# Prompt scores of a sparse-attention layer as three fp32r products of split queries and keys

## The chip, the cores and the metric

The kernel runs on one core of a Trainium2 chip. Its time is the device time of one execution in microseconds, and the number compared is the median of several runs. The engines are named as in the profile: PE is TensorE's matmul stream and PEld its weight loads, DVE is VectorE, ACT is ScalarE, POOL is GpSimd, and SP is SyncE, whose queue issues every DMA here.

## What is computed

One inference step of a decoder trunk of two layers, for a prompt of 512 tokens and 8 samples of one token. Layer 0 mixes a pooling branch with a matrix memory. Layer 1 is sparse attention with 16 query heads in 4 groups of 4; each group shares keys and values. The part that the change touches is layer 1's attention of the prompt, where two branches score the rotated queries against two sets of rotated keys (with 8 blocks of 64 in the prompt and 16 to be chosen, the selected branch sees all of them, so both branches are causal over 512 keys):

```python
o_s = sel_attend(q_rot, q_pos, idx, rows)      # keys of the selected branch
o_w = win_attend(q_rot, q_pos, kv_w, k_pos)    # keys of the window branch
# in both: s = einsum(q, k) * HEAD_DIM ** -0.5; p = masked_softmax(s, mask); o = einsum(p, v)
o = gate[..., 0:1] * o_c + gate[..., 1:2] * o_s + gate[..., 2:3] * o_w
```

All inputs and outputs are float32.

## The kernel before

All activations lie transposed in SBUF: 128 partitions by 16 blocks by 520 columns (512 prompt tokens and 8 samples). A projection is 16 weight blocks against those 520 columns in two halves of 260. Each product is made of fp32r halves: weights and activations are split into a high part (the value rounded to fp32r) and a low part (the rest), and three matmuls, high by high, high by low and low by high, are summed in PSUM (`project`, L442). ScalarE makes the high part of each weight tile (`split_hi`, L398; `split_half`, L406, half a tile), GpSimd the low part in four instructions (`split_lo`, L414).

Each engine runs its own program in the order in which the code is written, and waits on semaphores; nothing is scheduled at run time. Layer 1 loops over the four groups g. A group has 14 projection tiles j:

- j = 0 to 3 are the queries of the four heads. ScalarE copies the halves crosswise, VectorE multiplies by cosine and sine (L2311 to L2314), and the rotated queries stand in `qt`.
- j = 4 to 9 are keys and values of the three branches. Rotated keys (j = 6 and 8) stand in `kT[:, 0]` and `kT[:, 1]`. Their rows, and those of the values, are turned back by TensorE (`rows`, L1400), copied by ScalarE into `rs` and `vr` (L1815), and sent to HBM from there by SP (`row_out`, L1135). Meanwhile the samples' cached pages go through a ring of buffers.
- j = 10 to 13 are the gate projections of the four heads. They are cut into pieces that fill TensorE between the turns of the attention.

The attention of a group is a loop of 16 turns n, with head jj = n // 4 and query tile i = n % 4. In turn n TensorE transposes the probabilities of the turn (L1586), makes the scores of turn n + 1 (`scores`, L1513), a piece of a projection, the transposition of the combined rows of turn n - 1 (`back`, L1536), in even turns the sample's value products (`values`, L1547), and the products with the values (L1611, L1615, L1619). VectorE copies half of the transposed probabilities (L2424), adds the causal mask and takes the maxima of turn n + 1 (L2340 to L2343), weighs, brings back the turned rows of turn n - 1 (`backed`, L1960) and combines the branches (L2359 to L2361). ScalarE copies the other half of the transposed probabilities (L1875), makes the exponentials of turn n + 1 (L1863), and in some turns half a weight split (L406).

The scores of a turn are two plain fp32 matmuls, one a branch, of the query tile against i + 1 blocks of keys, into PSUM banks 0 and 1:

```python
for r in range(2):
    mm = M(PS[:, r, 0:(i + 1) * P], lhsT=qt[:, jj, i * P:(i + 1) * P],
           rhs=kT[:, r, 0:(i + 1) * P], start=True, stop=True)
```

On SP's queue the pages of the samples (L1126, L1121) and the rows stand in one order. `UNITS` puts units 32 to 39 at j = 11, and five `row_out` transfers behind them. Units 36 to 39 wait for the value products of turn 4.

Just ahead of the attention, at j = 9, VectorE makes the maximum and the probabilities of the samples (L2271 to L2285), TensorE takes these up at L1496, and turn 0's scores follow at once.

Of the kernel before, what the change touches and what calls it, by code (L numbers as in the profile page):

```python
# [14 lines left out]
F32 = mybir.dt.float32  # L15
# [6 lines left out]
P = 128  # L22
# [176 lines left out]
def trunk(nc, I, O):  # L199
    ctx = ExitStack()  # L200
    with ctx:
# [5 lines left out]


        XY = sb("xy", [P, KT, TA])
        WR = sb("w_raw", [P, 2, KT, P])  # L210
# [16 lines left out]

        def scratch(spec):

            at, out = 0, {}  # L230
            for name, shape in spec:
                n = int(np.prod(shape))
                v = SC[:, at:at + n]
# [11 lines left out]
        with nc.sbuf_tensor("quick_gap0", [P, Q_A], F32), nc.sbuf_tensor("quick_ab", [P, 4 * Q_N], F32R) as QA, \  # L245
                nc.sbuf_tensor("quick_gap1", [P, Q_B - Q_A - 4 * Q_N], F32), nc.sbuf_tensor("quick_c", [P, 2 * Q_N], F32R) as QB:
            pass
        SC = sb("scratch", [P, SC_LEN])
# [26 lines left out]
        GM0, GD = SC[0:4, GR0 + 4672:GR0 + 4680], SC[0:4, GR0 + 4680:GR0 + 4720]  # L275
        S1 = scratch([("c1", (C1_N,)), ("bg", (4,)), ("few", (1152,)), ("kT", (2, TA)),
                      ("vr", (2, NT * DH)), ("rs", (3, NT * DH)), ("r1", (TA,)), ("qr", (QPK, TA)), ("qt", (QPK, TA)),
                      ("pr", (4, 512)), ("pt", (2, 512)), ("kcb", (32,)), ("vcT", (QPK, NB)), ("sc", (16, NB)),
                      ("st", (8, 2)), ("gw", (48, NT)), ("kd", (6, NS)), ("zq", (264,)), ("qc", (32,)),
                      ("zs", (QPK, NS)), ("kv", (4, NPG, DH)), ("vw", (512,)), ("cst", (4, 16)),  # L280
                      ("on", (3, 32)), ("gdr", (8,)), ("dst", (12,)), ("pnb", (P,))])
        S1["pn"] = S1["pnb"].rearrange("p (a b) -> p a b", a=4)
# [12 lines left out]
        S1["kmr"], S1["kmT"] = keymeans[:, 0:P], keymeans[:, P:2 * P]  # L295
        S1["rd2"] = keymeans[0:NS].rearrange("p (a b) -> p a b", a=2)
        HRS, XSG = XR[:, 1], XR[:, 0, 0:KT * NS].rearrange("p (k b) -> p k b", b=NS)
        rowsq = row1 + D + P + 1024
# [895 lines left out]
        def _(pe):  # L1194
# [195 lines left out]
            for g in range(4):  # L1390
# [118 lines left out]
                def scores(n):  # L1509

                    jj, i = n // 4, n % 4
                    for r in range(2):
                        mm = M(PS[:, r, 0:(i + 1) * P], lhsT=qt[:, jj, i * P:(i + 1) * P],  # L1513
                               rhs=kT[:, r, 0:(i + 1) * P], start=True, stop=True)
                    mm.then_inc(S["at_s"], 1)
# [164 lines left out]
        def _(act):  # L1680
# [127 lines left out]
            for g in range(4):  # L1808
                def rows(x):
# [13 lines left out]
                for j in range(10):  # L1823
# [6 lines left out]
                    if 4 <= j < 8:  # L1830
                        keys(2 * (j - 4))
                        if j > 4:
                            rows(j - 5)
                        keys(2 * (j - 4) + 1)
                    if j == 9:

                        dst = S1["dst"]
# [20 lines left out]
                def expo(n):  # L1858
# [3 lines left out]
                    for r in range(2):  # L1862
                        ins = A(pr[:, 2 * (n % 2) + r, 0:L], PS[:, r, 0:L], ACT.Exp,  # L1863
                                bias=S1["st"][:, 4 + n % 2, r:r + 1], scale=SCALE,
# [7 lines left out]
                for n in range(16):  # L1872
# [6 lines left out]
                    if n < 15:  # L1879
                        expo(n + 1)  # L1880
                    if g == 3 and n == 15:
                        split_hi(act, own, Tile(A_BASE, 13, g, 14).ahead(2))
# [60 lines left out]
        def _(dve):  # L1943
# [281 lines left out]
            for g in range(4):  # L2225
# [12 lines left out]
                def other_half(c):  # L2238
# [4 lines left out]
                    step(ins)  # L2243

                def spread(ap):

                    return ap.rearrange("p (o b) -> p o b", o=1).broadcast_to([P, QPK, NS])

                for j in range(10):
# [8 lines left out]
                    if j == 8:  # L2258

                        dve.wait_ge(S["d_mean"], 2 * g + 2)  # L2260
                        fresh = PS[64:96, 6, 256:256 + P]
# [5 lines left out]
                        step(TS(dst[64:96, 7:8], dst[64:96, 6:7], -SCALE, None, ALU.mult))  # L2267
                    if j == 9:

                        dve.wait_ge(S["n_rows_or_new_keys"], 4 + g + 1)  # L2270
# [60 lines left out]


                dve.wait_ge(S["dec_or_probs_t"], 4 + g + 1)
                def maxima(n):
# [3 lines left out]
                    for r in range(2):  # L2338
                        blk = PS[:, r, i * P:(i + 1) * P]
                        ins = TT(blk, blk, c1[:, C1_NEG:C1_NEG + P], ALU.add)  # L2340
                    step(ins)
                    step(V.tensor_reduce(st[:, 2 + n % 2], PS[:, 0:2, 0:(i + 1) * P], AX, ALU.max))
                    TS(st[:, 4 + n % 2], st[:, 2 + n % 2], -SCALE, None, ALU.mult).then_inc(S["at_nm"], 1)  # L2343
# [76 lines left out]
                for n in range(16):  # L2420
# [100 lines left out]
```

## Time and profile before

| | us |
|---|---|
| median of 3 runs | 2135.3 (2135.09 to 2135.7) |
| span of the profiled execution | 2133.5 |
| PE busy in it | 2103.8 (99%) |
| DVE, ACT, POOL busy | 1107.6, 771.5, 618.7 |
| plain fp32 scores (L1513), 256 records | 80.0 as summed durations |

The profiled execution's own time is not listed apart from the runs; its span is 1.8 us below their median. A record of a matmul holds its latency, so summed durations count overlaps twice; what a matmul costs in a stream is the step from start to start. A plain fp32 matmul is two records in the trace. A row of the timeline merges records of one kind: its first number is the start, the second the time from the first start to the last end.

### The profile page before, as it was taken

How to read it: one execution, taken by the hardware profiler on the slowest of the kernel's cores; microseconds unless marked ns; L12 is line 12 of the kernel's file. 1: busy time of each engine (PE TensorE's matmuls, PEld its weight loads, DVE VectorE, ACT ScalarE, POOL GpSimd, SP SyncE). 2: the span in 40 equal slices, each digit the busy share in tenths (PEclk: the TensorE clock that was granted, in tenths of full speed). 3: DMA queues.
4: the chain of work that ended last, by engine and by line, in shares of the span. 5: the costliest groups of instructions: out<-in, count | busy, mean ns of one | idle time of the engine just before them, and what ended most of it. 6: DMA issues, size and time to landing. Idle time of an engine off the chain costs nothing.

```text
span 2133.5 us, 43258 instructions
## 1 busy us (share of the span) xinstructions
PE 2103.8 (99%) x17683; PEld 1999.6 (94%) x17683; DVE 1107.6 (52%) x2036; ACT 771.5 (36%) x1091; POOL 618.7 (29%) x472
## 2 busy tenths in 40 slices
PE   7999999999999999999999999999999999999998
PEld 7999999989999899998998998999999998999998
DVE  6422325235152369885246532664337642568886
ACT  5311123233232353463234322442234422346554
POOL 2444443424434240004330243214331242212000
PEclk9999999999999999999999999999999999999999
DMA  7333555637447334556554345353545246342344
GB/s 257 97 86 103 157 154 119 201 109 188 144 107 215 109 95 140 145 139 199 147 134 113 98 109 150 99 144 81 153 115 138 81 116 167 90 135 71 108 126 135
DMA packets 455914, 281.43 MB, mean 132 GB/s; under 512 B 19640, under 2 KB 446200, under 8 KB 454419
## 3 DMA queue, kind: packets, MB, share of 16 engines
q1 hardware_dynamic: 455723, 278.73, 47.2%
q8 instruction: 139, 2.28, 0.5%
q14 instruction: 52, 0.43, 0.1%
HBM read 249.87 MB, written 45.99 MB: 139 GB/s over the span
## 4 chain that ended last, share of the span: by engine, by line
PE 92%; DVE 5%; ACT 1%; issue 1%; DMA 0%; SPq 0%; DVEq 0%; ACTq 0%
PE ps L442 61%; PE ps L670 11%; PE ps L1513 3%; PE ps L1611 2%; PE ps L1586 2%; PE ps L1615 2%; PE ps L1412 1%; PE ps L1547 1%; PE ps L1338 1%; PE ps L1437 1%; PE ps L1282 1%; DVE h_lo L536 1%; DVE h_lo L552 1%; PE ps L1265 1%; PE ps L1347 1%
## 5 line engine op out<-in xcount | busy, mean ns | idle before, releaser
L414 POOL TENSOR_TENSOR w_lo<-w_raw,w_hi 128x512 fp32r<-128x512 f32 (+1 forms) x468 | 618.5, 1354 | 1333.5 <-ACT w_hi L398 995.6
L442 PE MATMUL ps<-h_hi,w_hi 128*128 128x260 f32 x3840 | 802.4, 290 | 5.5 <-DVE h_lo L552 5.4
L442 PE MATMUL ps<-h_hi,w_lo 128*128 128x260 f32 x3840 | 774.1, 283 | 0.0
L442 PE MATMUL ps<-h_lo,w_hi 128*128 128x260 f32 x3840 | 772.4, 283 | 0.0
L442 PEld LDWEIGHTS ps<-h_hi,w_hi 128*128 128x128 f32 x3840 | 596.4, 189 | 29.3 <-issue 17.0
L442 PEld LDWEIGHTS ps<-h_hi,w_lo 128*128 128x128 f32 x3840 | 592.2, 189 | 0.0
L442 PEld LDWEIGHTS ps<-h_lo,w_hi 128*128 128x128 f32 x3840 | 591.2, 188 | 0.0
L398 ACT ACTIVATE w_hi<-w_raw 128x2048 fp32r<-128x2048 f32 x108 | 205.9, 1907 | 534.4 <-PE ps L442 515.4
L520 DVE TENSOR_TENSOR scratch<-ps,rstd 128x520 f32<-128x520 f32 x48 | 33.6, 700 | 266.1 <-PE ps L442 265.5
L1863 ACT ACTIVATE scratch<-ps,scratch 128x128 f32<-128x128 f32 (+3 forms) x128 | 66.4, 524 | 126.2 <-DVE scratch L2343 125.8
L670 PE MATMUL ps<-h_hi,w_hi 128*128 128x260 f32 x384 | 108.5, 282 | 0.2 <-issue 0.2
L670 PE MATMUL ps<-h_lo,w_hi 128*128 128x260 f32 x384 | 108.4, 282 | 0.0
L670 PE MATMUL ps<-h_hi,w_lo 128*128 128x260 f32 x384 | 108.3, 282 | 0.0
L1850 ACT ACTIVATE rstd<-ps 64x520 f32<-64x520 f32 x24 | 14.5, 603 | 207.2 <-PE ps L442 207.2
L1513 PE MATMUL ps<-scratch 128*128 128x128 f32 (+3 forms) x256 | 80.0, 435 | 0.0
L670 PEld LDWEIGHTS ps<-h_hi,w_hi 128*128 128x128 f32 x384 | 72.3, 188 | 0.5 <-issue 0.3
L670 PEld LDWEIGHTS ps<-h_lo,w_hi 128*128 128x128 f32 x384 | 72.3, 188 | 0.0
L670 PEld LDWEIGHTS ps<-h_hi,w_lo 128*128 128x128 f32 x384 | 72.2, 188 | 0.0
L670 PE MATMUL ps<-quick_ab,w_hi 128*128 128x260 f32 x384 | 70.2, 284 | 0.6 <-DVE w_lo L624 0.6
L2310 DVE TENSOR_TENSOR scratch<-ps,scratch 128x520 f32<-128x520 f32 x16 | 11.2, 700 | 113.8 <-ACT rstd L1851 113.8
L2228 DVE COPY scratch<-ps 128x512 f32<-128x512 f32 x32 | 22.1, 691 | 80.8 <-PE ps L1412 75.4
L597 ACT ACTIVATE w_hi<-w_unsplit 128x1024 fp32r<-128x1024 f32 x36 | 38.0, 1061 | 66.2 <-DVE w_unsplit L606 59.2
(412 smaller groups left out, 2685.0 us busy)
## 6 DMA issues: line engine op xcount, KB each, us to landing
w_raw<-in_w_in SPq DMA_DIRECT2D x113, 1024.0 KB, 5.8
w_raw<-in_w_out SPq DMA_DIRECT2D x48, 512.0 KB, 5.4
scratch<-in_cache_kv_sel SPq DMA_DIRECT2D x256, 64.0 KB, 1.9
scratch<-in_cache_kv_win SPq DMA_DIRECT2D x128, 128.0 KB, 2.5
scratch<-in_cache_kv_cmp SPq DMA_DIRECT2D x256, 64.0 KB, 2.0
out_kvw_s<-in_cache_kv_win SPq DMA_DIRECT2D x24, 512.0 KB
x_scratch<-xy SPq DMA_DIRECT2D x2, 4160.0 KB, 14.4
x_res<-x_scratch SPq DMA_DIRECT2D x32, 260.0 KB, 2.8
```

The source lines that it names most:

```text
L398: nc.scalar.activation(WH[:, t.w, :, n], WR[:, t.p, :, n], ACT.Copy).then_inc(S["w_hi"], 1); own.done("w_hi")
L414: ins = nc.gpsimd.tensor_tensor(WL[:, t.w, k:k + 4, 0:n], WR[:, t.p, k:k + 4, 0:n], WH[:, t.w, k:k + 4, 0:n].bitcast(F32), ALU.subtract)
L442: mm = nc.tensor.matmul(PS[0:m, bank + c, 0:HALF], lhsT=w[:, t.w, k, 0:m], rhs=h[:, k, c * HALF:(c + 1) * HALF], start=(at == 0 and x == 0 ...
L520: ins = nc.vector.tensor_tensor(halves(out), ps2(t), halves(RS[:]), ALU.mult)
L597: nc.scalar.activation(WH[:, a, k], of, ACT.Copy).then_inc(S["q_hi"], 1)
L670: mm = nc.tensor.matmul(PS[:, bank, 0:HALF], lhsT=w[:, a, kk], rhs=h[:, y], start=(x in (0, 1, 3) and y == 0 and z == 0), stop=(y == 7 and ...
L1513: mm = M(PS[:, r, 0:(i + 1) * P], lhsT=qt[:, jj, i * P:(i + 1) * P], rhs=kT[:, r, 0:(i + 1) * P], start=True, stop=True)
L1586: mm = T(PS[:, 4 + r, s * P:(s + 1) * P], pr[:, 2 * (n % 2) + r, s * P:(s + 1) * P], ident)
L1611: M(PS[:, to, 0:P], lhsT=pt[:, 0, s * P:(s + 1) * P], rhs=vr[:, 0, s * P:(s + 1) * P], start=(s == 0), stop=(s == i))
L1615: M(PS[:, to, P:2 * P], lhsT=pt[:, 1, s * P:(s + 1) * P], rhs=vr[:, 1, s * P:(s + 1) * P], start=False, stop=(s == i), skip_group_check=True)
L1863: ins = A(pr[:, 2 * (n % 2) + r, 0:L], PS[:, r, 0:L], ACT.Exp, bias=S1["st"][:, 4 + n % 2, r:r + 1], scale=SCALE, accum_out=S1["st"][:, n ...
L2228: CP(pt[:, 1], PS[:, 7, :]).then_inc(S["d_kb"], 1); own.done("d_kb")
```

## The change

The scores are made of split operands. The high part of a head's rotated queries goes to a buffer of its own as fp32r, and the low part replaces the queries in `qt`; the same is done for both keys, with the low part in `kT`. A score is then three fp32r matmuls. In the first query tile of each head (i = 0) both branches go side by side into bank 0 by one matmul of 256 columns, and the readers of that tile follow.

High parts are copies on ScalarE (`query_hi` and two lines at j = 9), low parts subtractions on VectorE (`lo`). There are six of each per group: queries of heads 0 and 1 (copied at j = 4 and 5, subtracted at j = 8), two keys (copied at j = 9; the first subtracted at j = 9, the second after it), and queries of heads 2 and 3 (in turns 5 and 9). The high parts of heads 2 and 3 lie in `rs[:, 0]` and `rs[:, 1]`, so their copies wait for the group's row transfers. SP's program and GpSimd's are the same in both kernels.

```diff
+        QLO, KLO = S1R["qt"], S1R["kT"]
+        QHI = [XYR[:, 14, 0:TP], XYR[:, 15, 0:TP], S1R["rs"][:, 0], S1R["rs"][:, 1]]
+
+        def key_hi(g):
+
+            if g < 3:
+                return XYR[:, 12:14]
+            return S1R["c1"][:, C1_COS:C1_COS + 2 * TA].rearrange("p (a b) -> p a b", b=TA)
...
                     jj, i = n // 4, n % 4
-                    for r in range(2):
-                        mm = M(PS[:, r, 0:(i + 1) * P], lhsT=qt[:, jj, i * P:(i + 1) * P],
-                               rhs=kT[:, r, 0:(i + 1) * P], start=True, stop=True)
+                    if n in (0, 8, 12):
+                        pe.wait_ge(S["score_lo"], 6 * g + {0: 4, 8: 5, 12: 6}[n])
+                    q, L = slice(i * P, (i + 1) * P), (i + 1) * P
+                    khi = key_hi(g)
+                    for r in range(2 if i else 1):
+                        ks = (khi[:, r, 0:L], KLO[:, r, 0:L]) if i else (khi[:, :, 0:P], KLO[:, :, 0:P])
+                        to = PS[:, r, 0:L] if i else PS[:, 0, 0:2 * P].rearrange("p (a b) -> p a b", b=P)
+                        for x, (a, b) in enumerate(((QHI[jj], ks[0]), (QHI[jj], ks[1]), (QLO[:, jj], ks[0]))):
+                            mm = M(to, lhsT=a[:, q], rhs=b, start=(x == 0), stop=(x == 2))
                     mm.then_inc(S["at_s"], 1)
...
+                def query_hi(jj):
+
+                    if jj == 0 and g == 0:
+                        act.wait_ge(S["x_saved"], 32)
+                    if jj >= 2:
+                        act.wait_ge(S["row_out"], 80 * g + 80)
+                        act.wait_ge(S["row_first"], 16 * g + 16)
+                    else:
+                        act.wait_ge(S["ws_in_or_rotated"], 4 + 6 * g + jj + 1)
+                    A(QHI[jj], qt[:, jj, 0:TP], ACT.Copy).then_inc(S["score_hi"], 1); own.done("score_hi")
...
+                    if j in (4, 5):
+                        query_hi(j - 4)
                     if j == 9:
+                        act.wait_ge(S["ws_in_or_rotated"], 4 + 6 * g + 6)
+                        for r in range(2):
+                            A(key_hi(g)[:, r, 0:TP], kT[:, r, 0:TP], ACT.Copy).then_inc(S["score_hi"], 1)
+                            own.done("score_hi")
...
                     if n < 15:
                         expo(n + 1)
+                    if n in (5, 9):
+                        query_hi((n + 3) // 4)
...
+                def lo(c):
+
+                    dve.wait_ge(S["score_hi"], 6 * g + c + 1)
+                    if c in (2, 3):
+                        dve.wait_ge(S["a_rowT"], 6 * g + (3, 5)[c - 2])
+                        out, of, hi = KLO[:, c - 2, 0:TP], kT[:, c - 2, 0:TP], key_hi(g)[:, c - 2, 0:TP]
+                    else:
+                        jj = c if c < 2 else c - 2
+                        out, of, hi = QLO[:, jj, 0:TP], qt[:, jj, 0:TP], QHI[jj]
+                    TT(out, of, hi.bitcast(F32), ALU.subtract).then_inc(S["score_lo"], 1); own.done("score_lo")
...
                     if j == 8:
 
+                        lo(0)
+                        lo(1)
...
                     if j == 9:
+                        lo(2)
...
+                lo(3)
                 dve.wait_ge(S["dec_or_probs_t"], 4 + g + 1)
...
                     weight(n)
+                    if n in (5, 9):
+                        lo(4 + (n - 5) // 4)
```

On ScalarE in turns 5 and 6 of a group (`at_nm` is the maxima, `at_T` the transposed probabilities), before and then after:

```order
L1875 ACTIVATE scratch<-ps 128x256 [waits at_T]
L1863 ACTIVATE scratch<-ps,scratch 128x384 [waits at_nm,at_pta]
L1863 ACTIVATE scratch<-ps,scratch 128x384
L406 ACTIVATE w_hi<-w_raw 128x1024 [waits at_exp]
L1875 ACTIVATE scratch<-ps 128x384 [waits at_T,w_hi]
L1863 ACTIVATE scratch<-ps,scratch 128x512 [waits at_nm,at_pta]
```

```order
L1911 ACTIVATE scratch<-ps 128x256 [waits at_T]
L1899 ACTIVATE scratch<-ps,scratch 128x384 [waits at_nm,at_pta]
L1899 ACTIVATE scratch<-ps,scratch 128x384
L1845 ACTIVATE scratch_rounded<-scratch 128x512 [waits row_first,row_out,at_exp]
L419 ACTIVATE w_hi<-w_raw 128x1024 [waits score_hi]
L1911 ACTIVATE scratch<-ps 128x384 [waits at_T,w_hi]
```

The copy of the queries of head 2 (L1845) now stands between the exponentials and the half weight split, with a wait for the row transfers.

On VectorE at the end of j = 8 and in j = 9 (L2326 and L2378 prepare the new keys' products, L2271 and L2323 take the maximum with them), before and then after:

```order
L2316 COPY scratch<-scratch 128x8 [waits ws_in_or_rotated]
L2326 TENSOR_TENSOR scratch<-scratch 128x64 [waits a_src]
L2326 TENSOR_TENSOR scratch<-scratch 128x64
L2271 TENSOR_TENSOR scratch<-scratch,ps 128x1 [waits n_rows_or_new_keys,d_prod]
L2272 TENSOR_SCALAR scratch<-scratch 128x1 [waits dve_step]
```

```order
L2368 COPY scratch<-scratch 128x8 [waits ws_in_or_rotated]
L2378 TENSOR_TENSOR scratch<-scratch 128x64 [waits a_src]
L2378 TENSOR_TENSOR scratch<-scratch 128x64
L2292 TENSOR_TENSOR scratch_rounded<-scratch,xy_rounded 128x512 [waits a_rowT,score_hi,d_prod]
L2323 TENSOR_TENSOR scratch<-scratch,ps 128x1 [waits n_rows_or_new_keys,score_lo]
L2324 TENSOR_SCALAR scratch<-scratch 128x1 [waits dve_step]
```

The subtraction of the first key (L2292) has come ahead of the maximum; the second one stands likewise between the last small copy of j = 9 and the mask of turn 0.

## Rows read from the trace of the kernel before

**Rows 1.** The page, part 4: shares of the chain that ended last.

```profile
PE 92%; DVE 5%; ACT 1%; issue 1%; DMA 0%; SPq 0%; DVEq 0%; ACTq 0%
```

**Rows 2.** Timeline of PE, group 1, scores of four widths; start, duration, engine, line.

```profile
1378.50 0.61 PE L1513 MATMUL ps<-scratch 128*128 128x128 f32 x4
...
1381.99 1.03 PE L1513 MATMUL ps<-scratch 128*128 128x256 f32 x4
...
1388.18 1.46 PE L1513 MATMUL ps<-scratch 128*128 128x384 f32 x4
...
1394.94 1.88 PE L1513 MATMUL ps<-scratch 128*128 128x512 f32 x4
```

**Rows 3.** Timeline of PE in a projection: pairs of fp32r matmuls of 260 columns.

```profile
1206.53 0.40 PE L442 MATMUL ps<-h_lo,w_hi 128*128 128x260 f32 x2
1206.77 0.40 PE L442 MATMUL ps<-h_hi,w_lo 128*128 128x260 f32 x2
```

**Rows 4.** Timeline of SP's queue, group 1: page loads, then the last row transfers.

```profile
1387.19 9.27 SPq L1126 DMA_DIRECT2D scratch<-in_cache_kv_sel  x16
...
1398.13 1.72 SPq L1135 DMA_DIRECT2D out_kvw_p<-scratch  x2
```

**Rows 5.** Timeline of ACT, turns 5 and 6 of group 1.

```profile
1393.27 1.06 ACT L406 ACTIVATE w_hi<-w_raw 128x1024 fp32r<-128x1024 f32 x1
...
1400.76 0.20 ACT L1863 ACTIVATION_READ_ACCUMULATOR scratch<-ps,scratch 128x1 f32 x1
```

**Rows 6.** Timeline of PE, group 1: value products, turn 6's transposition back, turn 7's transposes.

```profile
1385.96 1.08 PE L1547 MATMUL ps<-scratch 128*32 128x128 f32 x32
...
1400.26 0.27 PE L1536 MATMUL ps<-c_common,scratch 128*128 128x128 f32 x1
...
1403.14 1.04 PE L1586 MATMUL ps<-c_common,scratch 128*128 128x128 f32 x8
```

**Rows 7.** Line L1135 alone, last two row transfers of group 1: issue to landing.

```profile
DMA to landing us min/median/max: 3.8/3.9/4.1
```

**Rows 8.** Timeline of DVE, turns 5 and 6 of group 1; idle before, and what ended it.

```profile
1393.44 0.29 DVE L1960 TENSOR_SCALAR xy<-ps 128x128 f32<-128x128 f32 x1 [1.42 <-PE ps L1536]
1394.56 0.35 DVE L2359 TENSOR_SCALAR scratch<-ps,scratch 128x128 f32<-128x128 f32 x1 [0.83 <-PE ps L1619]
...
1395.65 0.56 DVE L2424 COPY scratch<-ps 128x384 f32<-128x384 f32 x1
1397.28 0.50 DVE L2340 TENSOR_TENSOR ps<-ps,scratch 128x128 f32<-128x128 f32 x2 [1.07 <-PE ps L1513]
```

**Rows 9.** Timeline of DVE, group 1, j = 9.

```profile
1347.75 0.16 DVE L2271 TENSOR_TENSOR scratch<-scratch,ps 128x1 f32<-128x1 f32 x1 [0.65 <-PE ps L1455]
...
1351.92 0.35 DVE L2285 TENSOR_SCALAR scratch<-scratch 128x256 f32<-128x256 f32 x1
...
1353.04 0.17 DVE L2303 COPY scratch<-x_res 128x8 f32<-128x8 f32 x1
```

**Rows 10.** Timeline of POOL over the same stretch.

```profile
1343.23 5.03 POOL L414 TENSOR_TENSOR w_lo<-w_raw,w_hi 128x512 fp32r<-128x512 f32 x4 [9.05 <-ACT w_hi L398]
1354.15 5.01 POOL L414 TENSOR_TENSOR w_lo<-w_raw,w_hi 128x512 fp32r<-128x512 f32 x4 [5.89 <-ACT w_hi L398]
```

**Rows 11.** Line L2314, a VectorE sum of two SBUF operands: ns, min/median/max.

```profile
L2314 DVE TENSOR_TENSOR scratch<-scratch,rstd x24: 699/1826/1836, 988.2 to 1829.1; 128x520 f32<-128x520 f32 x24
```

**Rows 12.** Timeline of PE, group 1, from the key rows to turn 0's scores.

```profile
1352.33 0.43 PE L1496 MATMUL ps<-c_common,scratch 128*128 128x64 f32 x2
...
1354.32 0.71 PE L1513 MATMUL ps<-scratch 128*128 128x128 f32 x4
```

**Rows 13.** Stretches at layer 0's output: busy time of each engine, granted clock, DMA.

```profile
785.00:790.00 5.00, 1.86 (x14) 1.72 (x13) 4.79 (x7) 1.27 (x2) 1.21 (x1) 0.95 0.44 119
790.00:793.00 3.00, 3.00 (x16) 3.00 (x15) 2.76 (x4) 0.00 (x0) 0.00 (x0) 0.51 1.04 324
793.00:797.00 4.00, 4.00 (x35) 4.00 (x34) 3.93 (x3) 2.45 (x2) 0.00 (x0) 1.00 0.02 8
```

More of the change, by code:

```diff
@@ L206, in sem @@
             return ctx.enter_context(nc.semaphore(name))
+        with nc.sbuf_tensor("xy_rounded", [P, KT, TA], F32R) as XYR:
+            pass
         XY = sb("xy", [P, KT, TA])
@@ L226, in trunk, with scratch @@
         FINAL = sb("final_rows", [P, 2 * KT * TA])
-        def scratch(spec):
+        def scratch(spec, of=None):
             at, out = 0, {}
@@ L232, in scratch @@
                 n = int(np.prod(shape))
-                v = SC[:, at:at + n]
+                v = (SC if of is None else of)[:, at:at + n]
                 if len(shape) == 2:
@@ L246, in trunk @@
                 nc.sbuf_tensor("quick_gap1", [P, Q_B - Q_A - 4 * Q_N], F32), nc.sbuf_tensor("quick_c", [P, 2 * Q_N], F32R) as QB:
+            pass
+        with nc.sbuf_tensor("scratch_rounded", [P, SC_LEN], F32R) as SCR:
             pass
@@ L275, in trunk @@
         GM0, GD = SC[0:4, GR0 + 4672:GR0 + 4680], SC[0:4, GR0 + 4680:GR0 + 4720]
-        S1 = scratch([("c1", (C1_N,)), ("bg", (4,)), ("few", (1152,)), ("kT", (2, TA)),
+        S1_SPEC = [("c1", (C1_N,)), ("bg", (4,)), ("few", (1152,)), ("kT", (2, TA)),
                       ("vr", (2, NT * DH)), ("rs", (3, NT * DH)), ("r1", (TA,)), ("qr", (QPK, TA)), ("qt", (QPK, TA)),
@@ L280, in trunk @@
                       ("zs", (QPK, NS)), ("kv", (4, NPG, DH)), ("vw", (512,)), ("cst", (4, 16)),
-                      ("on", (3, 32)), ("gdr", (8,)), ("dst", (12,)), ("pnb", (P,))])
+                      ("on", (3, 32)), ("gdr", (8,)), ("dst", (12,)), ("pnb", (P,))]
+        S1, S1R = scratch(S1_SPEC), scratch(S1_SPEC, SCR)
         S1["pn"] = S1["pnb"].rearrange("p (a b) -> p a b", a=4)
@@ L1862, in expo @@
                     for r in range(2):
-                        ins = A(pr[:, 2 * (n % 2) + r, 0:L], PS[:, r, 0:L], ACT.Exp,
+                        ins = A(pr[:, 2 * (n % 2) + r, 0:L], PS[:, r, 0:L] if n % 4 else PS[:, 0, r * P:(r + 1) * P], ACT.Exp,
                                 bias=S1["st"][:, 4 + n % 2, r:r + 1], scale=SCALE,
@@ L2338, in maxima @@
                     for r in range(2):
-                        blk = PS[:, r, i * P:(i + 1) * P]
+                        blk = PS[:, r, i * P:(i + 1) * P] if i else PS[:, 0, r * P:(r + 1) * P]
                         ins = TT(blk, blk, c1[:, C1_NEG:C1_NEG + P], ALU.add)
                     step(ins)
-                    step(V.tensor_reduce(st[:, 2 + n % 2], PS[:, 0:2, 0:(i + 1) * P], AX, ALU.max))
+                    step(V.tensor_reduce(st[:, 2 + n % 2], PS[:, 0:2, 0:(i + 1) * P] if i else
+                                         PS[:, 0, 0:2 * P].rearrange("p (a b) -> p a b", b=P), AX, ALU.max))
                     TS(st[:, 4 + n % 2], st[:, 2 + n % 2], -SCALE, None, ALU.mult).then_inc(S["at_nm"], 1)
```

## The prediction

> **What bounds the kernel now.** I read the chain of work that ended last first. 92% of it is TensorE [rows 1], so a microsecond taken from TensorE, or one it must wait, moves the end, as long as nothing else becomes late. Next I read TensorE's timeline in layer 1's attention, where the prompt scores stand. It gives the price of the old scores. Then I read, around the same turns, who is how early: ScalarE, VectorE and the DMA queue of SyncE. The change puts new waits on the first two. Times below are those of head group 1; the other three groups repeat them.
>
> I write turn n for pass n of the 16 in a group (head n // 4, query tile n % 4).
>
> **What the change takes off TensorE.** A plain fp32 score is two passes in the trace. Four passes (both branches) start to finish in 0.61, 1.03, 1.46 and 1.88 us for 128, 256, 384 and 512 columns [rows 2]; the last pass trails by its latency, so the steps are 0.112, 0.216, 0.32 and 0.43 us a pass, or 0.45, 0.87, 1.29 and 1.72 us a turn. The four add up to 4.33 us, and 16 heads make 69.3 us.
>
> The new form is three fp32r matmuls. The trace has fp32r at 260 columns only: pairs start 0.24 us apart, 0.12 us each [rows 3]. So 256 columns cost 0.118 us. For 384 and 512 columns the cost lies between the same rate scaled (0.177, 0.236) and one column per half pass of fp32 (0.162, 0.216: four passes of fp32 take 4 times as long as one of fp32r). I take the lower pair, since the fixed part of the 260-column step hides better behind a longer stream. A turn then costs 3 x 0.118, 6 x 0.118, 6 x 0.162 and 6 x 0.216, which is 0.35, 0.71, 0.97 and 1.30 us, together 3.33 us, or 53.3 us for 16 heads (56.6 at the upper pair). **Saved: 16.0 us, 4.0 per group** (3.2 to 4.1). All of it is on TensorE's path.
>
> **What it adds elsewhere.** Per group there are six copies of 512 columns on ScalarE, about 0.6 us each (a copy of 1024 takes 1.06 [rows 5]), and six subtractions on VectorE, 0.70 us for 520 columns undisturbed [rows 11]. The splits of heads 0 and 1 and the two copies of the keys fall where both engines wait for projections: no charge. If that cover were gone, they would cost 0.6 to 0.7 us apiece. The wait for the saved x in group 0 is on a transfer of layer 0's end and long over. Four places are left.
>
> *(a) The copy for head 2 in turn 5.* It goes into the buffer that holds rows on their way out, so ScalarE now waits there until all five row transfers of the group have landed. Those stand late in SyncE's queue. SyncE waits for the value products of turn 4, which end at 1385.96 + 1.08 = 1387.04 [rows 6]. It then issues 16 page loads until 1396.46, and only behind them the row transfers, until 1399.85 [rows 4]. The last issues take 3.8 to 4.1 us to land [rows 7]: about 1403.0. ScalarE would be at the new copy at 1393.27, behind the exponentials of turn 6, where now the half split begins [rows 5]. **It waits some 9.7 us**, and behind it on its queue stand the half split of the next weights, the copy of turn 6's transposed probabilities and the exponentials of turn 7. VectorE stops too: its subtraction needs the copy, and behind it stand the bring-back of turn 4, the combine of turn 5, and all of turn 6.
>
> TensorE meets this at the transpose of the combined rows of turn 5, at 1400.26 before [rows 6]; less the savings of two score turns (0.32 and 0.42) it would be there at 1399.5. Now: landed 1403.0, copy to 1403.65, subtraction to 1404.4, bring-back 0.3 (0.29 [rows 8]), combine 1.09 [rows 8], so 1405.85. That is 6.35 us of idle TensorE. After it VectorE does the copy of turn 6 (0.56 [rows 8]) and the maxima of turn 7; from their start to the end of the exponentials of turn 7 takes 1400.96 - 1397.28 = 3.7 us [rows 5, 8]. So those end at 1410.1, while the transposes of turn 7 would have begun at 1403.14 [rows 6] less 0.74, at 1402.4. The loss is 7.7 us in group 1. In groups 0 and 3 the landing comes 0.3 to 0.7 us sooner after the value products, so **7.4 us per group** (6.9 to 8.0). Head 3's copy in turn 9 waits for the same counts, by then reached.
>
> *(b) The first subtraction of keys.* It stands on VectorE ahead of the maximum for the new keys, which began at 1347.75 after 0.65 us of waiting [rows 9]: almost room for 0.70 us. But GpSimd splits weights from 1343.23 to 1348.26 [rows 10], and a VectorE sum of two SBUF operands of that size mostly takes 1.83 instead of 0.70 us [rows 11]; the long ones start beside GpSimd's split, and it ends 0.57 us after the GpSimd instruction that it met (1.83 less a quarter of 5.03). So it ends at 1348.83, and the maximum is 1.1 us late. That chain had no slack: its last row ends at 1351.92 + 0.35 = 1352.27 and TensorE takes it up at 1352.33 [rows 9, 12]. TensorE waits 1.1 us.
>
> The Trainium skill, "SBUF — State Buffer", SBUF: two separate sides, says that the two engines share one port pair as an exclusive lock, held for a whole instruction, with the loser fully blocked. By that rule the subtraction is held as in the rows; without it the sum would be 2.4 us per group less, which is rival 1 below.
>
> *(c) The second subtraction of keys.* Scores of turn 0 wait for it. Undisturbed it would follow the small copy that ended at 1353.04 + 0.17 [rows 9] and be done at 1353.95, before the scores at 1354.32 [rows 12]. But (b) moves it by 1.1 us, into GpSimd's next split, which starts at 1354.15 [rows 10]. The small copy and the subtraction then each meet a GpSimd instruction of 1.25 us; scores start between 1356.2 and 1357.3. I take 1356.7 for both (b) and (c): **2.4 us per group** (0.1 to 3.0). One more wait, in turn 2, where VectorE's copy stands ahead of the maxima, costs 0.1.
>
> *(d) The clock.* Before, TensorE was idle for 3.14 of 5 us; then the granted clock stood at its lower level, 1.2 GHz, for some 3.5 us, with 16 matmuls in 3 us against 35 in 4 us at 2.4 GHz [rows 13]. An idle of 6.35 us should do the same. From the wait to turn 7 TensorE has 2.9 us of work, and a wait of 1.3 us absorbs a part: **0.8 us per group** (0 to 2.2).
>
> The Trainium skill, "TensorE: Matmul & The Clock Gate", part 1, says the throttled state is the default and activity releases it; by that rule (d) is not zero.
>
> **The sum.** Per group -4.0 + 7.4 + 2.4 + 0.1 + 0.8 = +6.7 us; four groups make +27 us. The profiled execution has a span of 2133.5 us, and the median of the runs, 2135.3 us, lies 1.8 us above it; the same 1.8 us should lie around the new one. So 2135.3 + 27 = **2162 us**, slower. At the lower ends (0.1, 0.1, 6.9, 0, -4.1) it is +12, or 2147; at the upper ends (3.0, 0.1, 8.0, 2.2, -3.2) +40, or 2175.
>
> **The rivals.**
>
> Rival 1: the copy waits as in (a), but VectorE's key subtractions slip between GpSimd's instructions and the clock holds. -4.0 + 7.4 + 0.2 = +3.6 per group, 2150 us. For it: undisturbed the subtraction nearly fits the gap of 0.65 us. Against it: the median of 24 rows at 1.83 us [rows 11].
>
> Rival 2, faster: the row transfers are in time, so the copy in turn 5 waits for nothing, and only (b) and (c) are paid. -4.0 + 2.5 = -1.5 per group, 2129 us; without (b) and (c) 2120 us. This decides at a landing before about 1396.6: ScalarE's copy, VectorE's subtraction, bring-back and combine take 2.9 us and must end by 1399.5. For it: SyncE issues nothing else in between than those 16 loads. Against it: its order is the same in both kernels, the loads alone run to 1396.46, and the wait asks for all five transfers.
>
> Rival 3: the change is not what it says on TensorE; fp32r at 384 and 512 columns costs a full fp32 pass (0.32, 0.43). Then nothing is saved: 3 x 0.118 + 6 x 0.118 + 6 x 0.32 + 6 x 0.43 = 5.6 us a head against 4.33, +5 us per group instead of -4, near 2198 us. Against it: at 260 columns fp32r takes 0.12 where fp32 takes 0.216 at 256.
>
> **How the numbers follow.** Forecast 60% (2155 to 2176); rival 1, with all between it and the forecast, 22%; rival 2 7%; rival 3 3%; longer clock loss or a second wait in the turns after, above 2178, 8%. The range 2146 to 2178 takes the forecast and rival 1. A measurement of this kernel tells 0.2% (about 4 us) from no change. Faster 0.06, same 0.02, slower 0.92; the same comes from rival 2 with a later landing.
>
> **What would show it.** On TensorE's timeline, scores of 3 or 6 matmuls with steps near 0.118, 0.162 and 0.216 us. On ScalarE, a gap of about 10 us before the second query copy, four times, ended by a DMA. On TensorE, four idle stretches near 6 us that end with VectorE's combine, and a granted clock below 1 behind them. VectorE's first key subtraction at about 1.7 us, and TensorE late by 1 us at the products after the key rows. If the gaps on ScalarE are missing, or the landing comes earlier after turn 4's value products than 16 us, (a) is wrong and the time falls towards rival 2.

## The result and the profile after

The changed kernel takes 2163.1 us (median of 4 runs, 2162.03 to 2165.21) against 2135.5 us in the runs beside it (2135.09 to 2136.71): ratio 1.0131, 95% interval 1.0117 to 1.0144. It is 27.6 us slower. Its profiled execution has a span of 2160.2 us, 26.7 us more than before. Lines have moved: L455 is what was L442, L1533 the scores, L1555 `back`, L1605 the transposes, L1899 the exponentials, L2415 the last step of the combine.

The page first: the chain that ended last. It answers to [rows 1].

```profile
PE 84%; DVE 9%; issue 3%; ACT 2%; SPq 1%; DMA 0%; DVEq 0%; ACTq 0%
```

TensorE had 92% of it. VectorE's share has grown by 4 points, and "issue" by 2 points; some 20 us are 1% of the span. So the new time is not in more matmul work; TensorE waits. The largest waits of TensorE in layer 1 (waiter, its line, what it waited for; us in total, times, longest) say where:

```profile
PE ps L1555 <- DVE scratch L2415: 20.9, 4, 6.1
PE ps L1509 <- DVE scratch L2337: 4.0, 4, 1.2
PE ps L1533 <- DVE scratch_rounded L2292: 3.3, 4, 1.6
```

Each comes four times, once a group. The first is the stall in the attention, the other two the late start ahead of it. The waits of ScalarE over the same stretch show who caused the first:

```profile
ACT scratch_rounded L1845 <- issue: 36.5, 4, 9.9
```

Now turn 5 of group 1 on the timeline, SP's queue, ACT, DVE and PE one after the other. It answers to [rows 4 to 6, 8].

```profile
1394.06 8.26 SPq L1139 DMA_DIRECT2D scratch<-in_cache_kv_sel  x16
...
1403.99 1.67 SPq L1148 DMA_DIRECT2D out_kvw_p<-scratch  x2
...
1399.64 0.20 ACT L1899 ACTIVATION_READ_ACCUMULATOR scratch<-ps,scratch 128x1 f32 x1
1408.50 0.63 ACT L1845 ACTIVATE scratch_rounded<-scratch 128x512 fp32r<-128x512 f32 x1 [8.66 <-issue]
...
1415.39 0.20 ACT L1899 ACTIVATION_READ_ACCUMULATOR scratch<-ps,scratch 128x1 f32 x1
...
1409.23 0.69 DVE L2292 TENSOR_TENSOR scratch_rounded<-scratch,scratch_rounded 128x512 fp32r<-128x512 f32 x1 [10.33 <-ACT scratch_rounded L1845]
...
1411.06 0.29 DVE L2415 TENSOR_TENSOR scratch<-scratch,ps 128x128 f32<-128x128 f32 x1
...
1392.84 1.08 PE L1566 MATMUL ps<-scratch 128*32 128x128 f32 x32
...
1401.49 0.48 PE L1533 MATMUL ps<-xy_rounded 128*128 128x512 f32 x1
1401.81 0.40 PE L1533 MATMUL ps<-scratch_rounded,xy_rounded 128*128 128x512 f32 x1
1402.05 0.40 PE L1533 MATMUL ps<-xy_rounded,scratch_rounded 128*128 128x512 f32 x1
...
1411.40 0.35 PE L1555 MATMUL ps<-c_common,scratch 128*128 128x128 f32 x1 [4.65 <-DVE scratch L2415]
1411.68 1.94 PE L1566 MATMUL ps<-scratch 128*32 128x128 f32 x32
...
1416.07 1.06 PE L1605 MATMUL ps<-c_common,scratch 128*128 128x128 f32 x8
```

Read it backwards. TensorE is idle for 4.65 us at L1555, until VectorE's combine has ended. VectorE has been idle for 10.33 us, until ScalarE's copy. ScalarE has been idle for 8.66 us, and no engine released it: the last row transfers were issued by 1405.66, and the copy starts 2.84 us later. What releases it is a landing. SP's row transfers of that stretch (length of an issue in ns, first and last start; then issue to landing):

```profile
L1148 SPq DMA_DIRECT2D out_kvw_p<-scratch x2: 781/816/850, 1404.0 to 1404.8; - x2
...
DMA to landing us min/median/max: 3.3/3.6/3.6
```

The last one was issued at 1404.8 and landed 3.6 us later, at 1408.4; the copy starts at 1408.50.

Behind the stall, 32 value products take 1.94 us; before they took 1.08 [rows 6]. The stretches around it show why (the columns are those of [rows 13]: busy time of PE, PEld, DVE, ACT and POOL, the granted clock, the DMA engines' busy share and GB/s):

```profile
1405.50:1411.40 5.90, 1.25 (x11) 1.04 (x10) 1.99 (x6) 2.18 (x3) 1.10 (x1) 1.00 0.40 120
1411.40:1415.00 3.60, 3.60 (x40) 2.98 (x41) 3.43 (x7) 0.86 (x3) 3.60 (x4) 0.53 0.02 5
1415.00:1418.00 3.00, 2.98 (x26) 2.82 (x26) 2.56 (x8) 1.19 (x3) 0.26 (x1) 1.00 0.53 154
```

After 4.65 of 5.9 us without a matmul the granted clock stands near its lower level, 1.2 GHz, over the next 3.6 us, and TensorE works all of that time at half speed.

The late start, at j = 9 of group 1, on POOL, DVE and PE. It answers to [rows 9, 10, 12].

```profile
1349.18 5.03 POOL L427 TENSOR_TENSOR w_lo<-w_raw,w_hi 128x512 fp32r<-128x512 f32 x4 [8.14 <-ACT w_hi L411]
1360.09 5.48 POOL L427 TENSOR_TENSOR w_lo<-w_raw,w_hi 128x512 fp32r<-128x512 f32 x4 [5.88 <-ACT w_hi L411]
...
1349.33 1.17 DVE L2368 COPY scratch<-scratch 128x8 f32<-128x8 f32 x1
1350.53 2.52 DVE L2378 TENSOR_TENSOR scratch<-scratch 128x64 f32<-128x64 f32 x2
1353.09 1.67 DVE L2292 TENSOR_TENSOR scratch_rounded<-scratch,xy_rounded 128x512 fp32r<-128x512 f32 x1
...
1360.09 0.17 DVE L2355 COPY scratch<-x_res 128x8 f32<-128x8 f32 x1
1360.29 1.66 DVE L2292 TENSOR_TENSOR scratch_rounded<-scratch,xy_rounded 128x512 fp32r<-128x512 f32 x1
...
1359.38 0.43 PE L1509 MATMUL ps<-c_common,scratch 128*128 128x64 f32 x2 [0.95 <-DVE scratch L2337]
...
1362.01 0.39 PE L1533 MATMUL ps<-xy_rounded 128*128 128x256 f32 x1 [0.57 <-DVE scratch_rounded L2292]
```

Both subtractions run beside a split of GpSimd and take 1.67 and 1.66 us. The small copy ahead of the second one (L2355) takes 0.17 us here; in group 3 it meets the split too and takes 1.10.

A compact measure serves for all kernels below: on TensorE's timeline, from the start of turn 0's scores to that of turn 15's (the stall lies within), and from turn 15's to the next group's turn 0 (the late start lies within). In us:

| kernel | turn 0 to 15, groups 0 to 3 | turn 15 to next 0, into groups 1 to 3 |
|---|---|---|
| before | 93.85, 93.47, 93.46, 93.47 | 149.75, 149.73, 149.75 |
| after | 97.51, 97.46, 98.31, 99.22 | 151.27, 151.27, 152.45 |
| e1 rows first | 90.80, 90.84, 90.82, 90.88 | 151.28, 151.27, 152.47 |
| e2 key early | 98.01, 98.61, 98.24, 99.03 | 149.52, 149.52, 152.43 |
| e3 both | 90.91, 90.94, 90.92, 90.91 | 149.52, 149.49, 152.42 |
| e6 turn later | 96.18, 94.89, 94.79, 93.61 | 151.22, 151.27, 152.47 |
| e10 split waits | 90.90, 90.91, 90.91, 90.88 | 149.52, 149.52, 149.74 |

### The profile page after: what moved, and what is told of

Its sections match the earlier page's. It is cut to its first block, busy times and chain, and to the rows that moved or that the text cites. A ratio compares the mean times of both kernels' runs of the same rounds, so it can differ in the third digit from the quotient of the medians.

```text
span 2160.2 us, 43510 instructions
## 1 busy us (share of the span) xinstructions
PE 2101.1 (97%) x17763; PEld 2013.9 (93%) x17763; DVE 1151.3 (53%) x2060; ACT 787.3 (36%) x1115; POOL 624.5 (29%) x472
## 4 chain that ended last, share of the span: by engine, by line
PE 84%; DVE 9%; issue 3%; ACT 2%; SPq 1%; DMA 0%; DVEq 0%; ACTq 0%
PE ps L455 56%; PE ps L683 11%; PE ps L1533 2%; PE ps L1630 2%; PE ps L1605 1%; PE ps L1425 1%; PE ps L1634 1%; PE ps L1566 1%; PE ps L1351 1%; PE ps L1450 1%; PE ps L1295 1%; SPq L1139 1%; DVE h_lo L549 1%; DVE scratch_rounded L2292 1%; DVE h_lo L565 1%
## 5 line engine op out<-in xcount | busy, mean ns | idle before, releaser
L455 PE MATMUL ps<-h_hi,w_hi 128*128 128x260 f32 x3840 | 788.0, 286 | 5.5 <-DVE h_lo L565 5.4
L455 PE MATMUL ps<-h_hi,w_lo 128*128 128x260 f32 x3840 | 774.3, 283 | 0.0
L455 PE MATMUL ps<-h_lo,w_hi 128*128 128x260 f32 x3840 | 772.9, 283 | 0.0
L455 PEld LDWEIGHTS ps<-h_hi,w_hi 128*128 128x128 f32 x3840 | 595.3, 189 | 18.0 <-issue 9.3
L455 PEld LDWEIGHTS ps<-h_hi,w_lo 128*128 128x128 f32 x3840 | 592.6, 189 | 0.0
L455 PEld LDWEIGHTS ps<-h_lo,w_hi 128*128 128x128 f32 x3840 | 591.9, 189 | 0.0
L1899 ACT ACTIVATE scratch<-ps,scratch 128x128 f32<-128x128 f32 (+3 forms) x128 | 66.4, 523 | 120.9 <-DVE scratch L2397 120.5
L683 PE MATMUL ps<-h_hi,w_hi 128*128 128x260 f32 x384 | 108.5, 282 | 0.2 <-issue 0.2
L1886 ACT ACTIVATE rstd<-ps 64x520 f32<-64x520 f32 x24 | 14.5, 603 | 207.2 <-PE ps L455 207.2
L683 PEld LDWEIGHTS ps<-quick_ab,w_hi 128*128 128x128 f32 x384 | 59.0, 188 | 0.8 <-DVE w_lo L637 0.8
```

What stands on the lines that cost most here:

```text
L455: mm = nc.tensor.matmul(PS[0:m, bank + c, 0:HALF], lhsT=w[:, t.w, k, 0:m], rhs=h[:, k, c * HALF:(c + 1) * HALF], start=(at == 0 and x == 0 ...
L683: mm = nc.tensor.matmul(PS[:, bank, 0:HALF], lhsT=w[:, a, kk], rhs=h[:, y], start=(x in (0, 1, 3) and y == 0 and z == 0), stop=(y == 7 and ...
L1899: ins = A(pr[:, 2 * (n % 2) + r, 0:L], PS[:, r, 0:L] if n % 4 else PS[:, 0, r * P:(r + 1) * P], ACT.Exp, bias=S1["st"][:, 4 + n % 2, r:r + ...
```

## The experiments

The theory: the scores themselves are cheaper, and the loss is two waits, one for the landing of the row transfers and one for subtractions that GpSimd's split holds up. The runs take these apart.

**e1, row transfers first.** The five transfers of a group are issued ahead of the page loads of j = 11 (left out between the two pieces below); nothing else differs from the changed kernel.

```diff
+                    if j == 11:
+                        sp.wait_ge(S["a_row"], 6 * g + 6)
+                        for x in (1, 2, 3, 4, 5):
+                            row_out(g, x)
...
-                    if j == 11:
-                        sp.wait_ge(S["a_row"], 6 * g + 6)
-                        for x in (1, 2, 3, 4, 5):
-                            row_out(g, x)
```

> The changed kernel with one edit on SyncE's queue: at j = 11 the five row transfers stand ahead of the page loads of units 32 to 39 and no longer behind them. Theory (the copy of head 2's queries waits for the landing of the rows): ScalarE's gap before that copy goes from 8.7 to 9.9 us to under 0.5, TensorE's four waits for the combine (20.9 us) go, the low clock behind them too, and 2163 falls by 7.3 us a group, 29 us, to about 2134. Rival (ScalarE and VectorE are overloaded by the added copies and subtractions in turn 5, whatever the rows do): the gap stays with another releaser and the time stays above 2155.

Measured: 2131.99 us (2130.46 to 2134.24), ratio to before 0.9984, 95% interval 0.9975 to 0.9994. All four stalls are gone and turn 0 to 15 takes 90.8 us. The order of one queue was worth 31.1 us. TensorE's waits that are left are those of the late start, unchanged:

```profile
PE ps L1509 <- DVE scratch L2337: 4.0, 4, 1.2
PE ps L1533 <- DVE scratch_rounded L2292: 3.3, 4, 1.6
```

**e5, the control.** The same edit in the kernel before, without the split scores.

> The kernel before, with one edit: the five row transfers of a group are issued ahead of the page loads of j = 11, as in e1. The split scores are not in it. Theory: in the kernel before nothing in the attention waits for the landing of the rows, so their place on SyncE's queue is worth nothing there: 2135 us, within 2 us. Rival: the old order itself costs time (late pages, late row buffers), and e1's gain is partly that of a better queue, not of a removed wait: 2131 us or less.

Measured: 2136.02 us (2134.29 to 2136.63), ratio 1.0, interval 0.9991 to 1.001. The new order of the queue gives nothing by itself; e1's gain is the wait that the change had put on it.

**e6, the copy one turn later.** In the changed kernel, the copy and the subtraction of head 2 stand in turn 6.

```diff
-                    if n in (5, 9):
+                    if n in (6, 9):
```

(on ScalarE and on VectorE alike)

> The changed kernel with one edit: the copy and the subtraction for head 2 stand in turn 6 instead of turn 5; SyncE's queue is as in the changed kernel. Theory (the loss is the landing of the rows against the copy's place): in turn 6 ScalarE is at the copy some 7 us later, the landing is about 2 us away, and turn 8's scores wait about 1 to 2 us. Of the 7.3 us per group some 1 to 2 are left, 2137 to 2140 us, against 2132 in e1. Rival (the wait costs the same wherever it stands, since ScalarE and VectorE still stop behind it in the middle of the attention): 2155 us or more.

Measured: 2150.46 us (2148.84 to 2151.75), ratio 1.007, interval 1.0053 to 1.0087. This lies between the two expected figures and meets neither. The copy did wait for 2.25 us, as expected, but it was not turn 8's scores that were late. First DVE, then PE, then the stretches around it:

```profile
1408.97 0.69 DVE L2292 TENSOR_TENSOR scratch_rounded<-scratch,scratch_rounded 128x512 fp32r<-128x512 f32 x1 [4.12 <-ACT scratch_rounded L1845]
1409.70 0.29 DVE L1998 TENSOR_SCALAR xy<-ps 128x128 f32<-128x128 f32 x1
1410.02 0.29 DVE L2506 TENSOR_TENSOR rstd<-rstd,ps 128x128 f32<-128x128 f32 x1
...
1410.45 1.19 PE L1605 MATMUL ps<-c_common,scratch 128*128 128x128 f32 x8 [2.43 <-DVE rstd L2506]
```

```profile
1407.90:1410.45 2.55, 0.12 (x2) 0.03 (x1) 1.37 (x4) 0.63 (x1) 0.00 (x0) 1.00 1.19 311
1410.45:1413.00 2.55, 2.54 (x16) 2.55 (x17) 2.08 (x6) 0.60 (x1) 0.00 (x0) 0.66 1.22 290
1413.00:1415.00 2.00, 2.00 (x12) 2.00 (x12) 0.98 (x5) 1.25 (x5) 0.00 (x0) 0.58 0.40 95
```

Behind the subtraction stands the bring-back of the sample's values (L2506), and turn 7's transposes wait for it: 2.43 us idle here, 10.8 us in four groups. Behind the idle time the low clock comes again in groups 0 to 2 (idle 3.64, 2.43 and 2.21 us); in group 3, after 2.53 us, it does not, and there turn 0 to 15 is shortest. So the loss does depend on the copy's place against the landing (18.5 us above e1, where the changed kernel is 31.1 above), but the expectation had left out who stands next on VectorE's queue, and the clock.

**e2, the first key earlier.** In groups 0 to 2 the first key's copy and subtraction move from j = 9 to j = 8 (in group 3 its buffer is not free yet).

```diff
+                    if j == 8 and g < 3:
+                        act.wait_ge(S["ws_in_or_rotated"], 4 + 6 * g + 5)
+                        A(key_hi(g)[:, 0, 0:TP], kT[:, 0, 0:TP], ACT.Copy).then_inc(S["score_hi"], 1)
...
                     if j == 8:
+                        if g < 3:
+                            lo(2)
...
                     if j == 9:
-                        lo(2)
+                        if g == 3:
+                            lo(2)
```

> The changed kernel with one edit: in groups 0 to 2 the first key's copy and subtraction stand at j = 8 and no longer at j = 9 (group 3 as it was, its buffer is not free sooner). Theory (VectorE's subtraction is held by GpSimd's split and delays a chain without slack, and the second subtraction behind it): the late start of turn 0, 1.9 us a group by the distance from the group before, goes in groups 1 and 2 and as much in group 0: 5 to 7 us off, about 2157. Rival (that late start comes from the scores themselves or from the second subtraction alone): no more than 1 us off, 2162 to 2164.

Measured: 2158.31 us (2156.81 to 2160.13), ratio 1.0111, interval 1.0094 to 1.0128: 4.8 us less than the changed kernel, a little under the 5 to 7 expected. The distance from turn 15 to turn 0 returns to 149.52 us into groups 1 and 2, and stays at 152.43 into group 3.

**e3, both edits.**

> Both edits, of e1 and e2, in one kernel. If the two waits are all that the change lost, the effects add: 2163 - 29 - 6 = about 2128, which is what the scores save (some 12 us by their steps in the trace after, less the late start of group 3) against 2135.5 before, so faster than both kernels by 0.2 to 0.5% or more. Rival (something else of the change costs as well, the six copies and subtractions or a new wait later in the group): 2133 or above.

Measured: 2126.7 us (2126.29 to 2127.52), ratio 0.996, interval 0.9946 to 0.9975. The two edits add up (31.1 + 4.8 = 35.9; measured 36.4), so the two losses are separate.

**e10, GpSimd waits instead.** e2 moves the subtraction and so doesn't tell a lack of room in j = 9 from a hold by GpSimd. e10 is e1 with VectorE and ScalarE as in the changed kernel; only GpSimd's split of the weights of j = 10 waits until the first key subtraction is done. (e8 had the same wait at j = 11, where the split begins only after that subtraction. The subtraction still took 1.67 us, so e8 did not test the theory, and it missed the forecast: 2134.36 us, 2131.29 to 2138.94. TensorE's wait for the second subtraction rose from 3.3 to 5.6 us in its four groups, since in groups 0 and 1 too the small copy ahead of that met the split (1.30 us in group 1). e9, the same wait on top of e3, gave 2127.26 us, 2127.14 to 2127.5, which is e3's time and not the 2124 expected: its wait acted on nothing either.)

```diff
-            with pool.Fori(0, (O1_BASE + 2 - A_BASE) // 2) as i:
-                for j in range(2):
-                    split_lo(pool, Tile(A_BASE, j, i, 2))
+            with pool.Fori(0, 4) as g:
+                for j in range(14):
+                    if j == 10:
+                        pool.wait_ge(S["score_lo"], 6 * g + 3)
+                    split_lo(pool, Tile(A_BASE, j, g, 14))
+            for n in range(A_BASE + 56, O1_BASE + 2):
+                split_lo(pool, Tile(n, 0))
```

The loop is written by groups to place the wait; e8 has the same loop and gained nothing by it.

> e1 (row transfers first, no stall in turn 5) with one more edit, on GpSimd: in each group the split of the weights of j = 11, which runs in j = 9, waits until the first key subtraction is done. VectorE's and ScalarE's programs and orders are those of the changed kernel. In e1 the late start of the attention is left: TensorE waits 4.0 us at the products after the key rows and 3.3 us at turn 0's scores, summed over four groups. Theory (VectorE's subtractions and the small operations ahead of them are held by GpSimd's split): the first subtraction takes 0.7 instead of 1.67 us and the operations ahead of it shorten too, both waits of TensorE shrink to under 0.3 us a group, the distance from turn 15 to the next turn 0 returns to 149.5 us (151.3 in e1): 6 to 8 us less than e1's 2132, 2124 to 2126 us. Rival (there is no room for the subtractions in j = 9, whatever GpSimd does): the distance stays at 151 us or more, 2131 to 2133 us.

> e3_both (row transfers first; key 0 split at j = 8 in groups 0 to 2) with the same wait on GpSimd. In groups 0 to 2 the wait is already reached when GpSimd comes to it; it acts in group 3, where e3 left a wait of 1.2 and one of 1.6 us on TensorE. Theory (held by the split): these two go, 2.5 us less than e3's 2126.7, 2124 us. Rival (no room in group 3, whatever GpSimd does): 2127 us.

> As e8 (e1 and a wait of GpSimd for the first key subtraction), but the wait now stands at the split of the weights of j = 10. In e8 it stood at j = 11, whose split begins at 1352.94, after the first subtraction (1345.94 to 1347.61) is over, so e8 did not touch the split that runs beside it from 1342.03 to 1347.07. Theory (VectorE's subtractions and the small operations ahead of them are held by GpSimd's split): the first subtraction takes 0.7 instead of 1.67 us, the copy of 8 columns ahead of it 0.17 instead of 1.17, TensorE's wait at the products after the key rows (4.1 us in four groups) shrinks to under 0.3 us a group, the second subtraction then ends before the split of j = 11 can hold it, and the distance from turn 15 to the next turn 0 returns to about 149.5 us (151.3 and 152.5 in e1): 2124 to 2127 us. Rival (there is no room for the subtractions in j = 9, whatever GpSimd does): the distance stays at 151 us or more, 2131 to 2135 us.

Measured for e10: 2124.83 us (2124.05 to 2125.12), ratio 0.9948, interval 0.9932 to 0.9965. Its j = 9 in group 1, POOL and DVE:

```profile
1341.82 5.03 POOL L427 TENSOR_TENSOR w_lo<-w_raw,w_hi 128x512 fp32r<-128x512 f32 x4 [10.30 <-DVE scratch_rounded L2296]
...
1339.81 0.17 DVE L2372 COPY scratch<-scratch 128x8 f32<-128x8 f32 x1
1340.02 0.36 DVE L2382 TENSOR_TENSOR scratch<-scratch 128x64 f32<-128x64 f32 x2
1340.97 0.69 DVE L2296 TENSOR_TENSOR scratch_rounded<-scratch,xy_rounded 128x512 fp32r<-128x512 f32 x1 [0.59 <-DVE scratch L2382]
1344.17 0.16 DVE L2327 TENSOR_TENSOR scratch<-scratch,ps 128x1 f32<-128x1 f32 x1 [2.50 <-PE ps L1468]
```

The same three operations that took 1.17, 2.52 and 1.67 us in the changed kernel take 0.17, 0.36 and 0.69, and VectorE then has 2.50 us to spare. There was room; the hold took it. The late start is gone: TensorE has neither of its two waits in any of the four groups.

**e11, e3 with that wait at j = 10.**

> As e9 (e3_both and a wait of GpSimd for the first key subtraction), with the wait at the split of j = 10 instead of j = 11. In groups 0 to 2 the key is subtracted at j = 8 and the wait should be reached when GpSimd comes to it; it acts in group 3, where e3 left a wait of 1.2 and one of 1.6 us on TensorE. Theory (held by the split): these two go, the distance into group 3 returns from 152.4 to 149.5 us, 2124 us. Rival (no room in group 3, whatever GpSimd does): 2127 us.

Measured: 2124.29 us (2123.51 to 2124.32), ratio 0.9944, interval 0.9927 to 0.9961. With GpSimd's wait, moving the key earlier (e3's second edit) adds nothing that can be told. These two are the best versions: 11 us ahead of the kernel before, 38 us ahead of the change as it was made.

**e4, the waits alone.** The changed kernel with all its copies, subtractions and waits, but its scores are two plain fp32 matmuls again, made out of the low parts, so its scores leave out the high parts. The readers of the first query tile go back to two banks with it.

```diff
...
-                    for r in range(2 if i else 1):
...
-                        for x, (a, b) in enumerate(((QHI[jj], ks[0]), (QHI[jj], ks[1]), (QLO[:, jj], ks[0]))):
-                            mm = M(to, lhsT=a[:, q], rhs=b, start=(x == 0), stop=(x == 2))
+                    for r in range(2):
+                        mm = M(PS[:, r, 0:(i + 1) * P], lhsT=QLO[:, jj, i * P:(i + 1) * P].bitcast(F32),
+                               rhs=KLO[:, r, 0:(i + 1) * P].bitcast(F32), start=True, stop=True)
```

> The changed kernel with its copies, subtractions and waits, but with the scores made as before by two plain fp32 matmuls a turn (out of the low parts, so this kernel's scores leave out the high parts). It prices the new scores alone, as the difference to the changed kernel. By the steps from turn to turn in the trace after (0.08, 0.15, 0.24 and 0.32 us saved for the four query tiles, 3.1 us a group) the time is 2163 + 12 = 2175. By the working of the prediction (4.0 us a group) it is 2179. Rival (TensorE's saving was lost in waits and reaches nothing): 2163.

Measured: 2176.39 us (2173.04 to 2177.63), ratio 1.0188, interval 1.0171 to 1.0205: 13.3 us more than the changed kernel, where 12 was expected. This is not the price of the scores alone. TensorE's wait for the second subtraction comes to 5.6 us in it and 3.3 in the changed kernel, and its times are spread over 4.6 us. So it shows that the saving reaches the end, and its size only roughly.

**e7, the first tile's branches apart.** e3 with six matmuls of 128 columns in place of three of 256 where i = 0.

> e3_both with one part of the change undone: the scores of the first query tile are again one matmul a branch, of 128 columns into banks 0 and 1, six fp32r matmuls in place of three of 256 columns, and their readers are those of before. Theory: a short fp32r matmul has a floor at its weight load, so 128 columns cost nearly what 256 cost (0.11 to 0.12 us): 16 turns with 0.33 to 0.35 us more, 2132 us. Rival: the cost goes by columns (0.06 us), six cost what three do, and joining the branches bought nothing: 2127 us.

Measured: 2132.49 us (2130.73 to 2133.73), ratio 0.9984, interval 0.9975 to 0.9994: 5.8 us more than e3, 0.36 us a head. PE's timeline has the steps:

```profile
1399.76 0.31 PE L1533 MATMUL ps<-xy_rounded,scratch_rounded 128*128 128x128 f32 x1
1399.90 0.27 PE L1533 MATMUL ps<-scratch_rounded 128*128 128x128 f32 x1
1400.02 0.39 PE L1533 MATMUL ps<-xy_rounded,scratch_rounded 128*128 128x128 f32 x2
1400.24 0.28 PE L1533 MATMUL ps<-scratch_rounded 128*128 128x128 f32 x1
```

Some 0.11 us for 128 columns, where 256 cost 0.12. The expectation put this down to the load of the weights; the run shows the price and not its cause. Joining the two branches is nearly half of what the new scores save.

## Why the prediction held, and where it did not

The forecast was 2162 us and +27; measured were 2163.1 and +27.6. The waits came where they were forecast, but that the total is 0.6 us off is luck: the saving was taken 4.2 us too large and the costs some 5 us too large, and the two errors nearly cancel.

- **The saving: the step that failed.** "I take the lower pair, since the fixed part of the 260-column step hides better behind a longer stream", 0.162 and 0.216 us for 384 and 512 columns. At 512 columns the starts above are 0.24 us apart (1401.81 to 1402.05), in the mean of a turn 0.232, and at 384 columns 0.176. That is the upper pair (0.177, 0.236), the 256-column step scaled. The upper pair gives 12.7 us for 16 heads, not 16.0. Measured, with turn 2's small wait in it: turn 0 to 15 is 2.73 us shorter in e1 than before, turn 15 gives 0.23 (149.75 to 149.52), 2.96 a group, **11.8 us**; e4's 13.3 has other waits in it.
- **(a), the copy in turn 5: right in its mechanism, a little large.** ScalarE waited 8.66 us in group 1 and 9.1 in the mean (9.7 predicted), since 16 loads were issued in 8.26 us and not 9.27 [rows 4]. TensorE was idle for 4.65 to 6.1 us, 20.9 in all (6.35 a group predicted). e1 shows that the landing is the cause, e5 that it was no cost before. One sign that the prediction named would have misled: a landing earlier than 16 us after turn 4's value products was to mean that (a) is wrong. In group 1 it came 14.5 us after them (they ended at 1392.84 + 1.08 = 1393.92), and the wait was there all the same. The 16 us were the forecast itself; rival 2 needed a landing by about 1396.6 in the kernel before, 9.6 us after them.
- **(d), the clock: it fell at each of the four stalls, as said.** The loss of a stall was 7.3 us ((392.5 - 363.3) / 4, after against e1), idle 5.2 and 2.1 behind it. In the four stretches of low clock TensorE was busy for 3.12, 3.40, 3.20 and 4.47 us, 14.2 in all, and half of that, 7.1 us, is what the lower clock cost: most of the four times 2.1. The prediction had 7.4 with a second wait of 1.3 for turn 7's exponentials, and 0.8 more for the clock. The second wait did not come: the exponentials were over at 1415.59, and TensorE, at half speed, reached turn 7's transposes at 1416.07. That 1.3 and 0.8 make the measured 2.1 is luck. So 29.2 us stand against 32.8, and the difference is in the idle time.
- **(b) and (c), the subtractions: (b) right, (c) a little large.** The first took 1.67 us (1.7 said), and TensorE was 0.95 us late at the products after the key rows (1.1 said). With (c), the late start is 1.6 us in group 0 (TensorE's waits there, 1.0 and 0.6), 1.75 in groups 1 and 2 (151.27 - 149.52) and 2.9 in group 3: 8.0 us, against 9.6. The prediction let the small copy and the second subtraction each meet the split in every group. In groups 0 to 2 the copy got through as the split began (0.17 us) and the subtraction alone was held; only in group 3 were both. e10 shows the cause. The rule of the Trainium skill, "SBUF — State Buffer", SBUF: two separate sides, that the loser of the shared port pair is blocked for a whole instruction, agrees with it: 1.67 us beside GpSimd, 0.69 without.
- **What was not foreseen.** In the profiled execution after, layer 0's output (the stretches of [rows 13]) had the low clock for longer, and layer 1's first key work stood 0.7 us later (1020.01 for 1019.27). This is a spread between executions and not the change: over the runs here the same work stood at 1018.02 to 1020.01 with the change, and at 1018.95 and 1019.27 without it.

The sum: -11.8 + 29.2 + 8.0 + 0.7 = +26.1 us against 26.7 between the spans.

Rival 2 was the one to watch. It said that with the rows in time the change would give 2129 us, and 2120 without (b) and (c). e1 is that kernel, 2132, and e10 the other, 2124.8; both are 3 to 5 us slower than it said, about the size of the missing saving. Rival 1, which drops the clock's 0.8 with (b) and (c), fails on both its conditions, the subtraction's 1.67 us and the clock. Rival 3 fails on the steps.

## What to carry to other kernels

When a change puts a new use into a buffer that is on its way out, look at the queue that sends it: the transfer's place among unrelated loads sets the wait, and moving five issues was worth 31 us here where all of the arithmetic gained was 12. For an operation that is added in a gap, take its duration beside whatever GpSimd does there, and consider delaying GpSimd rather than moving the operation. Price a wait by everything queued behind it on each engine, and by the clock after it, not by the instruction that waits alone.

## What the runs showed of the hardware

- GpSimd's split held even very small VectorE operations between SBUF operands. A copy of 8 columns took 1.17 us beside it and 0.17 without, two sums of 64 columns 2.52 and 0.36. The copy and each of the two sums took about as long as one of the four GpSimd instructions beside them (5.03 / 4 = 1.26 us), so together the three small ones lost 3.2 us and the subtraction of 512 columns behind them 1.0. Another copy of 8 columns took 0.17 us as a split began and 1.10 where it met it.
- An fp32r matmul costs about the same at 128 columns (0.11 us) as at 256 (0.12), and above that goes by the columns (0.176 and 0.232 at 384 and 512).
- The lower clock followed the changed kernel's four stalls of 4.65 to 6.1 us, and nearly a third of what a stall cost was paid after it had ended. In e6 it followed stalls of 3.64, 2.43 and 2.21 us, and not one of 2.53.
